# One conditioning row, an affine map on ScalarE, modulation tiles one step ahead, and the last modulation tiles kept out of the lent slots

## The chip, the cores and the metric

The kernel runs on the 8 cores of one Trainium2 chip. Each core has TensorE (PE, with PEld for its weight loads), VectorE (DVE), ScalarE (ACT), GpSimd (POOL) and SyncE (SP), and 16 DMA engines that move data between HBM and the on-chip memory SBUF. The metric is the device time of the slowest core in microseconds (us). The time before is 700.84 us, the median of three runs (698.8 to 702.2).

## The reference, cut to what matters

The model is a short encoder of two layers over 1024 tokens of width 1024: a gated linear recurrence (HGRN2) and then sliding-window attention, each with an MLP. Before every sub-layer the stream is normalised and modulated by a vector `c`, one per sequence. What the change touches is the first of these:

```
c_act = silu(c)
sh1, sc1, g1, sh2, sc2, g2 = split(c_act @ ada_w[0] + ada_b[0], 6)
h = (x * rsqrt(mean(x*x) + EPS) * norm_mix[0]) * (1 + sc1) + sh1
proj = h @ w_in            # then the recurrence, the MLP, the second layer
```

With `m = norm_mix[0]`, `r` the reciprocal root and `s = c_act @ ada_w` without bias, `h` is `x * r` times a gain plus a shift per channel: gain `m * (1 + b_sc + s_sc)`, shift `b_sh + s_sh`. All 14 modulation vectors of the program are such products; 14 x 8 = 112 tiles of 128 x 1024 weights are multiplied by `c_act` and summed along their rows.

## The kernel before, in words

Channels lie on the 128 partitions, in KT = 8 groups `k`; tokens lie along the free dimension. Each engine has its own instruction list, written out by hand; they meet in semaphores alone. A DMA is issued in the order of the list that issues it: SP issues inputs, first modulation tiles and weights, POOL all later modulation tiles.

Products are made of two-part operands. A weight unit (128 x 1024) lands in a slot of `raw`, ScalarE writes its rounded part `w_hi` (`hi_upto`, L578) and VectorE the rest `w_lo` (`lo_upto`, L979); an activation has the same two parts, `h[:, k, 0]` (high, L608 of ScalarE) and `h[:, k, 1]` (low, L1061 of VectorE). TensorE adds high x high, high x low and low x high.

**The prologue.** SP loads `cact`, a 128-row copy of `c` (L490), then `x_all` in eight transfers (L492), the columns of constants, and the first 16 modulation tiles with four weight units among them (`first_ada`, L468; `unit`, L477). ScalarE applies Silu to `cact` (L583) and squares `x_all` (L591) into four buffers. VectorE adds pairs of squares (L1036), TensorE sums them over the partitions with a matrix of ones, ScalarE makes the root of each half of the tokens by Ln and Exp (`first_root`, L599 to L604), VectorE refines it (`first_refine`, L1042, L1046).

**The loop over k.** For each k VectorE multiplies two modulation tiles by `cact` and sums (`ada_tile`, L986), adds the bias (L997), forms the gain (L1000), writes `x_all = x * gain * root` (`scaled`, L1053), splits a weight unit at some k (L979) and, when ScalarE has written the high part `h = x_all + shift` (L608), writes the low part (`first_lo`, L1061). TensorE does 24 matmuls for each k into the eight banks of the first gates, `f0`: 16 that need the high part and 8 that need the low. For k = 0 these go in halves of the tokens. The units after `f0` are `i0`, `f1`, `i1` (up to unit 15) and then `q` (16 to 23), `g`, and so on.

**The modulation ring.** Tiles 16 to 111 go through a ring of `ADA_SLOTS` = 3 own slots (`ada_raw`) and, for the tiles before `ADA_BEFORE` = 92, `LENT` = 3 more that belong to `raw` (`raw[4]` to `raw[6]`). POOL issues the DMA of a tile (L546) when VectorE has summed the tile that had its slot before. Which slot it is says `ada_slot`. The weight units up to 15 use `raw` slots 0 to 3 alone; units 20, 21 and 22 are the first in the lent ones, and `unit` makes SP wait until VectorE has summed the last modulation tile of that slot. SP's list is in order, so unit 21 and all later ones are behind unit 20. In the last value stage (`i1`) VectorE sums tiles 85 to 88, splits units 16 to 18 (`lo_upto`), sums tiles 89 to 91, and then starts the query stage: `log_f_lo` (L1215), `both` (L1147) and the split of units 20 and 21.

Of the kernel before, what the change touches and what calls it, by code (L numbers as in the profile page):

```python
# [17 lines left out]
P = 128  # L18
CORES = 8
T = 1024  # L20
D = 1024
# [41 lines left out]
def ada_slot(t):  # L63
    return (t - ADA_FIRST) % (ADA_SLOTS + LENT) if t < ADA_BEFORE else (t - ADA_BEFORE) % ADA_SLOTS
# [79 lines left out]
def build(nc, xT, weights, ada, cbc_in, cols, consts_in, spans_in, masks_in, fin_in, out):  # L144
# [3 lines left out]
    with ctx:  # L148
        def sb(name, shape, dt=f32):
            return ctx.enter_context(nc.sbuf_tensor(name, shape, dt))  # L150
# [27 lines left out]
        stat = sb("stat", [P, 8, 16])  # L178
        ZONE_KB = 62
# [13 lines left out]
        q_all, z_all = sq_all[:, 1, :], sq_all[:, 2, :]  # L193
# [127 lines left out]
        def col(name, i=0, n=1):  # L321
            return vecs[:, COLS[name] + i:COLS[name] + i + n]
# [4 lines left out]
        def mod(v, k=0, n=1):  # L327
            return modv[:, KT * v + k:KT * v + k + n]
# [136 lines left out]
        def _(eng):  # L465
# [24 lines left out]
            eng.dma_start(cact[:, 0, :], cbc_in).then_inc(tables_in, 16)  # L490
# [3 lines left out]
            for a in range(ADA_FIRST):  # L494
                if a == 10:
                    eng.dma_start(consts[:, :], consts_in).then_inc(const_in, 16)
                if a == 14:
                    eng.wait_ge(sq_sum, KT // 2 + 1)
                if a in (2, 4, 8, 12):
                    unit((2, 4, 8, 12).index(a))  # L500
                first_ada(a)
# [64 lines left out]
        def _(eng):  # L566
# [16 lines left out]
            eng.activation(cact[:, 0, :], cact[:, 0, :], ACT.Silu).then_inc(c_done, 1)  # L583
# [8 lines left out]
            eng.preload_act_table_set("natural_log_exp_and_others")  # L592

            def first_root(i):

                half = slice((1 - i) * BANK, (2 - i) * BANK)
                y, at = rb_all[:, half], 4 * i
# [6 lines left out]
                eng.activation(z_all[:, half], y, ACT.Copy, scale=-0.5 / D).then_inc(rs0_step, 1)  # L604
# [13 lines left out]
            for k in range(1, KT):  # L618
                eng.wait_ge(first_mod, 2 * k + 1)
# [351 lines left out]
        def _(eng):  # L971
# [18 lines left out]
            def first_modulation(k):  # L990

                eng.wait_ge(first_in[k], 32)
                for v in range(2):
                    ada_tile(2 * k + v, v * KT + k)
                eng.wait_ge(ada_done, 2 * k + 2)
                of_k = lambda ap: ap.rearrange("p (v k) -> p v k", k=KT)[:, :, k]
                eng.tensor_tensor(of_k(mod(SH1, 0, 2 * KT)), of_k(ada_sum[:, 0:2 * KT]), of_k(col("adab", 0, 2 * KT)),  # L997
                                  ALU.add).then_inc(first_mod, 1)
                eng.wait_ge(first_mod, 2 * k + 1)
                eng.scalar_tensor_tensor(out=gain[:, 0, k:k + 1], in0=mod(SC1, k), scalar=1.0, in1=col("mix0", k),  # L1000
                                         op0=ALU.add, op1=ALU.mult).then_inc(first_mod, 1)
# [30 lines left out]
            for i in range(KT // 2):  # L1032
                a = 2 * i % 4
                for v, half in enumerate((slice(BANK, T), slice(0, BANK)) if i == 3 else (slice(0, T),)):
                    eng.wait_ge(sq_done, 2 * i + 2 + v)
                    eng.tensor_tensor(sq_all[:, a, half], sq_all[:, a, half], sq_all[:, a + 1, half], ALU.add).then_inc(sq_sum, 1)  # L1036

            def first_refine(i):

                half = slice((1 - i) * BANK, (2 - i) * BANK)  # L1040
                eng.wait_ge(rs0_step, 4 * i + 3)
                eng.scalar_tensor_tensor(out=q_all[:, half], in0=bank[i], scalar=D * EPS, in1=q_all[:, half],  # L1042
                                         op0=ALU.add, op1=ALU.mult).then_inc(rb_done, 1)
                eng.wait_ge(rs0_step, 4 * i + 4)
                eng.wait_ge(rb_done, 2 * i + 1)
                eng.scalar_tensor_tensor(out=rb_all[:, half], in0=q_all[:, half], scalar=3.0 * D, in1=z_all[:, half],  # L1046
# [9 lines left out]
            eng.wait_ge(c_done, 1)  # L1056
            eng.wait_ge(cols_in, 16)
            def first_lo(k, at, half=slice(0, T)):

                eng.wait_ge(hhi_done, at + 1)  # L1060
                eng.scalar_tensor_tensor(out=h[:, k, 1, half], in0=x_all[:, k, half], scalar=mod(SH1, k),  # L1061
                                         in1=h[:, k, 0, half].bitcast(f32), op0=ALU.add, op1=ALU.subtract)\
                   .then_inc(h_ready, 1)

            first_modulation(0)
            first_refine(0)
            scaled(0, slice(BANK, T))
            lo_upto(0)
            first_refine(1)
            scaled(0, slice(0, BANK))  # L1070
            first_lo(0, 0, slice(BANK, T))
            first_lo(0, 1, slice(0, BANK))
            for k in range(1, KT):
                first_modulation(k)
                scaled(k)
                lo_upto((None, 0, 1, 1, 2, 2, 3, 3)[k])
                first_lo(k, k + 1)
# [399 lines left out]
        def _(eng):  # L1477
# [4 lines left out]
            eng.wait_ge(ones_set, 1)  # L1482
            for i in range(KT // 2):
# [24 lines left out]
            for g in range(GROUPS):  # L1508
# [14 lines left out]
                if g == 0:  # L1523

                    for k in range(KT):
# [3 lines left out]
                        if k == 0:  # L1529
                            for half in (range(0, 4), range(4, TILES)):  # L1530
                                i = half[0] // 4
                                eng.wait_ge(hhi_done, i + 1)
                                eng.wait_ge(hi_done, 1)
                                for n in half:
                                    j = tile_at(n)
                                    mm(gate_bank(g, n), h[:, 0, 0, j * P:(j + 1) * P], wh, True, False, True)
                                eng.wait_ge(lo_done, 1)
                                for n in half:
                                    j = tile_at(n)
                                    mm(gate_bank(g, n), h[:, 0, 0, j * P:(j + 1) * P], wl, False, False, True)  # L1540
# [6 lines left out]
                        eng.wait_ge(hhi_done, k + 2)  # L1547
# [538 lines left out]
```

## Time and profile before

| | |
|---|---|
| median of the runs | 700.84 us (698.8 to 702.2) |
| the profiled execution | 698.0 us |
| its span on the slowest core, core 2 | 696.2 us |
| spans of the eight cores | 690.4 to 696.2 us |
| mean granted TensorE clock, dies 0 and 1 | 0.968, 0.968 |

The span is the time from the first to the last instruction of a core; the execution's own time is 1.8 us more. Busy times are sums of instructions, not time on a critical path. The rows that are used are of core 2.

### The profile page before, as it was taken

How to read it: one execution, taken by the hardware profiler on the slowest of the kernel's cores; microseconds unless marked ns; L12 is line 12 of the kernel's file. 1: busy time of each engine (PE TensorE's matmuls, PEld its weight loads, DVE VectorE, ACT ScalarE, POOL GpSimd, SP SyncE). 2: the span in 40 equal slices, each digit the busy share in tenths (PEclk: the TensorE clock that was granted, in tenths of full speed). 3: DMA queues.
4: the chain of work that ended last, by engine and by line, in shares of the span. 5: the costliest groups of instructions: out<-in, count | busy, mean ns of one | idle time of the engine just before them, and what ended most of it. 6: DMA issues, size and time to landing. Idle time of an engine off the chain costs nothing.

```text
span 696.2 us, 9446 instructions; the slowest of 8 cores (690.4 to 696.2 us)
## 1 busy us (share of the span) xinstructions
PE 630.8 (91%) x3480; PEld 543.4 (78%) x3480; DVE 562.1 (81%) x871; ACT 383.0 (55%) x565; POOL 73.2 (11%) x124
## 2 busy tenths in 40 slices
PE   3589999999999969899887999999998987999895
PEld 1367778887778869898787999999997775777774
DVE  1789778869996854798785999988988896888895
ACT  4622674344621356732464666645457767877783
POOL 0001011303323210000030000011410000000000
PEclk9899999999999988999997999999998998999999
DMA  8995646889999986412352798799994997699930
GB/s 262 336 333 195 184 148 228 235 292 281 305 307 330 329 268 217 132 51 88 109 159 85 229 309 278 256 299 336 332 319 154 295 336 245 209 322 326 310 102 30
DMA packets 45630, 166.43 MB, mean 239 GB/s; under 512 B 4960, under 2 KB 5088, under 8 KB 45584
## 3 DMA queue, kind: packets, MB, share of 16 engines
q1 hardware_dynamic: 31280, 113.91, 50.9%
q0 software_dynamic: 14160, 51.65, 23.5%
q8 instruction: 28, 0.46, 0.3%
q10 hardware_dynamic: 144, 0.26, 0.1%
q14 instruction: 18, 0.15, 0.1%
HBM read 165.28 MB, written 0.52 MB: 238 GB/s over the span
## 4 chain that ended last, share of the span: by engine, by line
PE 36%; issue 27%; DVE 21%; DMA 9%; ACT 4%; SPq 1%; POOL 0%; POOLq 0%; ACTq 0%; DVEq 0%
PE bank L1479 36%; DMA raw<-in_ada 4%; DVE ada_raw L986 3%; DVE w_lo L979 3%; DVE raw L986 3%; DMA raw<-in_weights 2%; DMA ada_h<-in_ada 2%; DVE x_all L1053 2%; DVE e_b L1161 1%; DVE ada_h L986 1%; ACT h L608 1%; DVE h L1061 1%; DMA ada_raw<-in_ada 1%; DVE bank L1094 1%; ACT w_hi L578 1%
## 5 line engine op out<-in xcount | busy, mean ns | idle before, releaser
L979 DVE TENSOR_TENSOR w_lo<-raw,w_hi 128x1024 fp32r<-128x1024 f32 x176 | 211.6, 1224 | 38.1 <-ACT w_hi L578 37.7
L578 ACT ACTIVATE w_hi<-raw 128x1024 fp32r<-128x1024 f32 x176 | 184.1, 1058 | 77.9 <-DMA raw<-in_weights 38.9
L1479 PE MATMUL bank<-w_hi,h 128*128 128x512 f32 x640 | 207.1, 405 | 14.7 <-ACT h L608 12.6
L1479 PEld LDWEIGHTS bank<-w_hi,h 128*128 128x128 f32 x640 | 120.1, 191 | 48.0 <-ACT h L608 16.6
L1479 PE MATMUL bank<-w_lo,h 128*128 128x512 f32 x320 | 125.6, 396 | 0.0
L1479 PE MATMUL bank<-hl,w_hi 128*128 128x384 f32 x288 | 88.4, 377 | 7.0 <-DVE hl L1301 6.5
L986 DVE CUSTOM_DVE_ANT_0 ada_raw<-ada_raw,cact 128x1024 f32<-128x1024 f32 x62 | 74.9, 1233 | 8.6 <-DMA ada_raw<-in_ada 8.5
L1479 PE MATMUL bank<-hl,w_lo 128*128 128x192 f32 x288 | 74.3, 258 | 0.0
L1479 PE MATMUL bank<-hid,w_hi 128*128 128x384 f32 x256 | 72.9, 359 | 0.0
L1479 PEld LDWEIGHTS bank<-w_lo,h 128*128 128x128 f32 x320 | 61.1, 191 | 13.4
L1479 PE MATMUL bank<-hid,w_lo 128*128 128x192 f32 x256 | 64.1, 250 | 0.0
L1479 PEld LDWEIGHTS bank<-hl,w_hi 128*128 128x128 f32 x288 | 56.9, 198 | 8.9 <-issue 7.2
L1479 PEld LDWEIGHTS bank<-hl,w_lo 128*128 128x128 f32 x288 | 58.1, 202 | 0.0
L546 POOL DMA_DIRECT2D ada_raw<-in_ada x59 | 31.8, 539 | 248.8 <-DVE ada_sum L986 248.8
L1479 PEld LDWEIGHTS bank<-hid,w_lo 128*128 128x128 f32 x256 | 48.9, 191 | 0.0
L1479 PE MATMUL bank<-h,w_hi 128*128 128x384 f32 x128 | 41.3, 387 | 7.5 <-DVE qg L1147 7.5
L1479 PEld LDWEIGHTS bank<-hid,w_hi 128*128 128x128 f32 x256 | 48.0, 188 | 0.0
L986 DVE CUSTOM_DVE_ANT_0 raw<-raw,cact 128x1024 f32<-128x1024 f32 x37 | 44.4, 1219 | 3.0 <-DMA raw<-in_ada 3.0
L1479 PE MATMUL bank<-w_hi,hid 128*128 128x512 f32 x128 | 40.1, 394 | 2.4 <-DVE w_lo L979 2.4
L683 ACT ACTIVATE v_ring<-bank 128x512 f32<-128x512 f32 x12 | 7.1, 595 | 49.5 <-PE bank L1479 49.5
L1479 PE MATMUL bank<-h,w_lo 128*128 128x192 f32 x128 | 33.6, 263 | 0.0
L1479 PEld LDWEIGHTS bank<-h,w_hi 128*128 128x128 f32 x128 | 25.9, 203 | 8.5 <-DVE qg L1147 8.3
(237 smaller groups left out, 944.2 us busy)
## 6 DMA issues: line engine op xcount, KB each, us to landing
raw<-in_weights SPq DMA_DIRECT2D x176, 512.0 KB, 7.5
ada_raw<-in_ada POOLq DMA_DIRECT2D x59, 512.0 KB, 7.3
raw<-in_ada POOLq DMA_DIRECT2D x37, 512.0 KB, 7.1
x_all<-in_xT SPq DMA_DIRECT2D x8, 512.0 KB, 10.9
ada_h<-in_ada SPq DMA_DIRECT2D x8, 512.0 KB, 17.8
raw_h<-in_weights SPq DMA_DIRECT2D x1, 2560.0 KB, 14.7
ada_raw<-in_ada SPq DMA_DIRECT2D x3, 512.0 KB, 18.0
ada_raw<-in_weights SPq DMA_DIRECT2D x1, 1536.0 KB, 19.1
```

The lines of the kernel that those rows point to most:

```text
L546: eng.dma_start(ada_place(t), ada[t]).then_inc(ada_in[ada_slot(t)], 16)
L578: eng.activation(w_hi[:, v % SPLIT, :], raw_place(v), ACT.Copy).then_inc(hi_done, 1)
L608: eng.activation(h[:, k, 0, half], x_all[:, k, half], ACT.Identity, bias=mod(SH1, k)).then_inc(hhi_done, 1)
L683: eng.activation(value_tile(n, gc), value_bank(g, n), ACT.Copy).then_inc(v_done, 1)
L979: eng.tensor_tensor(w_lo[:, v % SPLIT, :], raw_place(v), w_hi[:, v % SPLIT, :].bitcast(f32), ALU.subtract).then_inc(lo_done, 1)
L986: eng.tensor_tensor_reduce(out=ada_place(a), in0=ada_place(a), in1=cact[:, 0, :], scale=1.0, scalar=0.0, op0=ALU.mult, op1=ALU.add, accum_ ...
L1053: eng.scalar_tensor_tensor(out=x_all[:, k, half], in0=x_all[:, k, half], scalar=gain[:, 0, k:k + 1], in1=rb_all[:, half], op0=ALU.mult, op ...
L1061: eng.scalar_tensor_tensor(out=h[:, k, 1, half], in0=x_all[:, k, half], scalar=mod(SH1, k), in1=h[:, k, 0, half].bitcast(f32), op0=ALU.add ...
L1094: eng.tensor_tensor(z, z, f, ALU.subtract).then_inc(lnk_done, 1)
L1161: ins = eng.tensor_tensor(spans4[:, :, :, side, :], spans4[:, :, :, side, :], src[:, :, :, side, :], ALU.mult)
L1479: return eng.matmul(o, a, b, start=start, stop=stop, skip_group_check=loose)
```

## The change

- SP loads one row of `c` instead of 128. ScalarE applies Silu to this row, TensorE multiplies it by a row of ones into two banks (128 rows of copies), ScalarE copies these into `cact`. The table set with Ln and Exp is loaded between, and no longer after the squares.
- The root is left without the factor -0.5/D (one Copy less per half, L604); the factor goes into two small arrays, `mix_scaled` and `mix_base`, which VectorE makes once.
- VectorE's `scaled` is a plain product of `x_all` and the root (no gain). The gain and the shift are made by ScalarE in two ACTIVATEs on one column (`first_modulation`), and applied by ScalarE in two passes: one writes the high part of `h`, one writes the full result over `x_all`. VectorE's low part is their plain difference.
- VectorE's order in the loop: `scaled(k+1)` and the two modulation tiles of k+1 come before `first_lo(k)`.
- ScalarE makes both roots before it splits the first weight unit. TensorE's k = 0 does all high x high products, then all high x low ones.
- `ada_slot`: the last three tiles before `ADA_BEFORE`, 89 to 91, go to the three own slots. The last tiles of the lent slots are now 83, 84 and 85.

```diff
 def ada_slot(t):
-    return (t - ADA_FIRST) % (ADA_SLOTS + LENT) if t < ADA_BEFORE else (t - ADA_BEFORE) % ADA_SLOTS
+    return (t - ADA_BEFORE) % (ADA_SLOTS + LENT) if t < ADA_BEFORE - ADA_SLOTS else (t - ADA_BEFORE) % ADA_SLOTS
...
-            eng.dma_start(cact[:, 0, :], cbc_in).then_inc(tables_in, 16)
+            eng.dma_start(cact[0:1, 0, :], cbc_in[0:1, :]).then_inc(tables_in, 16)
...
-            eng.activation(cact[:, 0, :], cact[:, 0, :], ACT.Silu).then_inc(c_done, 1)
+            eng.activation(cact[0:1, 0, :], cact[0:1, 0, :], ACT.Silu).then_inc(c_done, 1)
+            eng.preload_act_table_set("natural_log_exp_and_others")
+            eng.wait_ge(c_done, 2)
+            eng.activation(cact[:, 0, :], banks2[1][:, :], ACT.Copy).then_inc(c_done, 1)
...
+            def first_modulation(k):
+
+                eng.wait_ge(first_mod, 2)
+                eng.wait_ge(ada_done, 2 * k + 2)
+                eng.activation(mod(SH1, k), ada_sum[:, k:k + 1], ACT.Identity, bias=col("adab", k))
+                eng.activation(gain[:, 0, k:k + 1], ada_sum[:, KT + k:KT + k + 1], ACT.Identity,
+                               bias=mix_base[:, k:k + 1], scale=mix_scaled[:, k:k + 1]).then_inc(first_mod, 1)
+                eng.wait_ge(first_mod, k + 3)
 
             def first_hi(k, half=slice(0, T)):
 
-                eng.activation(h[:, k, 0, half], x_all[:, k, half], ACT.Identity, bias=mod(SH1, k)).then_inc(hhi_done, 1)
+                eng.activation(h[:, k, 0, half], x_all[:, k, half], ACT.Identity, bias=mod(SH1, k),
+                               scale=gain[:, 0, k:k + 1]).then_inc(hhi_done, 1)
+                eng.activation(x_all[:, k, half], x_all[:, k, half], ACT.Identity, bias=mod(SH1, k),
+                               scale=gain[:, 0, k:k + 1]).then_inc(hhi_done, 1)
...
             first_root(0)
+            first_root(1)
             hi_upto(0)
-            first_root(1)
-            eng.wait_ge(first_mod, 1)
+            first_modulation(0)
...
             def scaled(k, half=slice(0, T)):
 
-                eng.wait_ge(first_mod, 2 * k + 2)
-                eng.scalar_tensor_tensor(out=x_all[:, k, half], in0=x_all[:, k, half], scalar=gain[:, 0, k:k + 1],
-                                         in1=rb_all[:, half], op0=ALU.mult, op1=ALU.mult).then_inc(xn_done, 1)
+                eng.tensor_tensor(x_all[:, k, half], x_all[:, k, half], rb_all[:, half], ALU.mult).then_inc(xn_done, 1)
...
-            first_modulation(0)
             first_refine(0)
             scaled(0, slice(BANK, T))
-            lo_upto(0)
             first_refine(1)
             scaled(0, slice(0, BANK))
-            first_lo(0, 0, slice(BANK, T))
-            first_lo(0, 1, slice(0, BANK))
-            for k in range(1, KT):
-                first_modulation(k)
-                scaled(k)
-                lo_upto((None, 0, 1, 1, 2, 2, 3, 3)[k])
-                first_lo(k, k + 1)
+            lo_upto(0)
+            for k in range(KT):
+                if k < KT - 1:
+                    scaled(k + 1)
+                    first_ada_tile(2 * k + 2)
+                    first_ada_tile(2 * k + 3)
+                if k == 0:
+                    first_lo(0, 0, slice(BANK, T))
+                    first_lo(0, 1, slice(0, BANK))
+                else:
+                    first_lo(k, k + 1)
+                if k % 2 and k < KT - 1:
+                    lo_upto((k + 1) // 2)
...
+            eng.wait_ge(c_done, 1)
+            for c in range(2):
+                ins = mm(bank[2 + c], ones_m[0:1, :], cact[0:1, 0, c * BANK:(c + 1) * BANK], True, True)
+            ins.then_inc(c_done, 1)
```

## Rows read from the trace of the kernel before

**Rows 1.** The page, busy us (share of the span) xinstructions.
```profile
PE 630.8 (91%) x3480; PEld 543.4 (78%) x3480; DVE 562.1 (81%) x871; ACT 383.0 (55%) x565; POOL 73.2 (11%) x124
```

**Rows 2.** The stretches view: stretch, us, busy by engine, granted clock, DMA share, GB/s.
```profile
28.00:35.00 7.00, 5.56 (x14) 4.41 (x15) 6.73 (x10) 2.03 (x4) 0.00 (x0) 0.54 1.01 340
...
148.00:160.00 12.00, 12.00 (x55) 9.93 (x54) 9.62 (x17) 9.12 (x15) 2.70 (x5) 1.00 0.79 237
...
200.00:241.00 41.00, 41.00 (x208) 34.12 (x208) 32.73 (x60) 6.43 (x10) 12.87 (x24) 1.00 1.00 328
...
260.00:267.00 7.00, 6.78 (x23) 6.37 (x24) 3.31 (x5) 3.49 (x7) 0.00 (x0) 0.53 0.94 321
```

**Rows 3.** The chain that ended last, 6 to 140 us: start, us, what.
```profile
6.76 16.69 DMA ada_h<-in_ada
...
46.56 1.14 DVE ada_h L986
...
48.88 0.17 DVE modv L997
...
49.28 1.30 DVE x_all L1053
...
50.66 1.16 ACT h L608
...
51.84 1.28 DVE h L1061
...
78.11 55.45 PE bank L1479 x254
```

**Rows 4.** The timeline, 9 to 30 us: start, us, engine, line, tiles [idle before].
```profile
9.61 1.06 ACT L591 ACTIVATE sq_all<-x_all 128x1024 f32<-128x1024 f32 x1 [2.01 <-DMA x_all<-in_xT]
...
12.07 6.33 PE L1479 MATMUL bank<-sq_all,ones_m 128*128 128x512 f32 x8 [12.07 <-DVE sq_all L1036]
...
22.18 0.69 ACT L599 ACTIVATE rb_all<-bank,eps 128x512 f32<-128x512 f32 x1 [0.26 <-PE bank L1479]
...
26.31 0.68 DVE L1042 SCALAR_TENSOR_TENSOR sq_all<-bank,sq_all 128x512 f32<-128x512 f32 x1
...
29.44 2.08 PE L1479 MATMUL bank<-w_hi,h 128*128 128x512 f32 x4 [6.50 <-ACT h L608]
```

**Rows 5.** The same view, TensorE at k = 1 and 2.
```profile
38.73 0.50 PE L1479 MATMUL bank<-w_hi,h 128*128 128x512 f32 x1 [1.17 <-ACT h L608]
...
45.29 0.50 PE L1479 MATMUL bank<-w_hi,h 128*128 128x512 f32 x1 [0.83 <-ACT h L608]
...
49.05 1.98 PE L1479 MATMUL bank<-w_hi,h 128*128 128x512 f32 x8
```

**Rows 6.** Groups by line and form, 24 to 78 us.
```profile
L979 DVE TENSOR_TENSOR w_lo<-raw,w_hi 128x1024 fp32r<-128x1024 f32 x4 | 4.9, 1218 | 0.0
...
L608 ACT ACTIVATE h<-x_all,modv 128x1024 fp32r<-128x1024 f32 x7 | 8.0, 1149 | 34.5 <-DVE x_all L1053 34.5
```

**Rows 7.** The timeline, 203 to 261 us.
```profile
203.85 0.33 SPq L512 DMA_DIRECT2D spans_raw<-in_spans  x1
...
231.90 1.22 DVE L986 CUSTOM_DVE_ANT_0 ada_raw<-ada_raw,cact 128x1024 f32<-128x1024 f32 x1 [0.17 <-DMA ada_raw<-in_ada]
...
239.79 1.23 DVE L986 CUSTOM_DVE_ANT_0 ada_raw<-ada_raw,cact 128x1024 f32<-128x1024 f32 x1
...
247.89 14.33 SPq L477 DMA_DIRECT2D raw<-in_weights  x10
...
248.21 0.76 DVE L1215 TENSOR_TENSOR lf_split<-lf,lf_split 128x256 fp32r<-128x256 f32 x2 [0.34 <-ACT lf_split L752]
...
254.60 1.06 ACT L578 ACTIVATE w_hi<-raw 128x1024 fp32r<-128x1024 f32 x1 [5.90 <-DMA raw<-in_weights]
...
260.23 0.69 PE L1479 MATMUL bank<-h,w_hi 128*128 128x384 f32 x1 [5.76 <-DVE qg L1147]
```

**Rows 8.** DMA issues, 205 to 235 us: KB each, median us to landing.
```profile
ada_raw<-in_ada POOLq DMA_DIRECT2D x9, 512.0 KB, 7.8
```

More of the change, by code:

```diff
@@ L178, in build @@
         stat = sb("stat", [P, 8, 16])
+        mix_scaled, mix_base = stat[:, 0, 0:KT], stat[:, 1, 0:KT]
         ZONE_KB = 62
@@ L499, in _ @@
                 if a in (2, 4, 8, 12):
-                    unit((2, 4, 8, 12).index(a))
+                    unit(a // 4)
                 first_ada(a)
@@ L591, in _ @@
                     eng.activation(sq_all[:, k % 4, half], x_all[:, k, half], ACT.Square).then_inc(sq_done, 1)
-            eng.preload_act_table_set("natural_log_exp_and_others")
             def first_root(i):
                 half = slice((1 - i) * BANK, (2 - i) * BANK)
-                y, at = rb_all[:, half], 4 * i
+                y, at = rb_all[:, half], 3 * i
                 eng.wait_ge(sums_done, i + 1)
@@ L618, in _ @@
             for k in range(1, KT):
-                eng.wait_ge(first_mod, 2 * k + 1)
+                first_modulation(k)
                 eng.wait_ge(xn_done, k + 2)
@@ L988, in ada_tile, with first_ada_tile @@
                                          accum_out=ada_sum[:, column:column + 1]).then_inc(ada_done, 1)
[L990 to L1001, printed above, removed]
+            def first_ada_tile(a):
+                eng.wait_ge(first_in[a // 2], 32)
+                ada_tile(a, a % 2 * KT + a // 2)
             def modulations(n):
@@ L1036, in _ @@
                     eng.tensor_tensor(sq_all[:, a, half], sq_all[:, a, half], sq_all[:, a + 1, half], ALU.add).then_inc(sq_sum, 1)
+            eng.wait_ge(cols_in, 16)
+            eng.tensor_scalar(mix_scaled, col("mix0", 0, KT), -0.5 / D, None, ALU.mult).then_inc(first_mod, 1)
+            eng.wait_ge(first_mod, 1)
+            eng.scalar_tensor_tensor(out=mix_base, in0=col("adab", KT, KT), scalar=1.0, in1=mix_scaled,
+                                     op0=ALU.add, op1=ALU.mult).then_inc(first_mod, 1)
+            eng.wait_ge(c_done, 3)
+            first_ada_tile(0)
+            first_ada_tile(1)
             def first_refine(i):
                 half = slice((1 - i) * BANK, (2 - i) * BANK)
-                eng.wait_ge(rs0_step, 4 * i + 3)
+                eng.wait_ge(rs0_step, 3 * i + 3)
                 eng.scalar_tensor_tensor(out=q_all[:, half], in0=bank[i], scalar=D * EPS, in1=q_all[:, half],
                                          op0=ALU.add, op1=ALU.mult).then_inc(rb_done, 1)
-                eng.wait_ge(rs0_step, 4 * i + 4)
                 eng.wait_ge(rb_done, 2 * i + 1)
-                eng.scalar_tensor_tensor(out=rb_all[:, half], in0=q_all[:, half], scalar=3.0 * D, in1=z_all[:, half],
+                eng.scalar_tensor_tensor(out=rb_all[:, half], in0=q_all[:, half], scalar=3.0 * D, in1=rb_all[:, half],
                                          op0=ALU.subtract, op1=ALU.mult).then_inc(rb_done, 1)
@@ L1529, in _ @@
                         if k == 0:
[L1530 to L1540, printed above, removed]
+                            eng.wait_ge(hi_done, 1)
+                            for n in range(TILES):
+                                if n % 4 == 0:
+                                    eng.wait_ge(hhi_done, n // 2 + 1)
+                                j = tile_at(n)
+                                mm(gate_bank(g, n), h[:, 0, 0, j * P:(j + 1) * P], wh, True, False, True)
+                            eng.wait_ge(lo_done, 1)
+                            for n in range(TILES):
+                                j = tile_at(n)
+                                mm(gate_bank(g, n), h[:, 0, 0, j * P:(j + 1) * P], wl, False, False, True)
                             for half in (range(0, 4), range(4, TILES)):
```

12 lines of the change are left out of this document (4 added, 8 removed).

## The prediction, made before the changed kernel was run

> **What bounds the kernel now.** I read the page first: TensorE is busy for 91% of the span and VectorE for 81% [rows 1], so what counts is where TensorE waits, and on whom. Then I read the two regions that the diff touches: the loop over k (28 to 84 us) and the hand-over from the value stage to the query stage (232 to 267 us).
>
> In the loop the chain that ended last doesn't lie on TensorE. One step of it is VectorE's two modulation tiles, 2 x 1.14, bias 0.17, gain as much, `scaled` 1.30, then ScalarE's high part 1.16, then VectorE's low part 1.28, and with the gaps between them this repeats every 6.57 us (k = 1 starts at 38.73 and k = 2 at 45.29; k = 7 at 78.11, and 39.38 is 6 x 6.56) [rows 3, 5]. TensorE works from 45.29 to 49.05 + 1.98 = 51.03 and then waits 0.83 us for ScalarE's high part. Its own pace is (1.98 - 0.39)/7 = 0.227 us a matmul, 0.39 being one alone, so 24 of them take 5.45 us. ScalarE is idle for 34.5 us of that region, each time for VectorE's `scaled` [rows 6]. So VectorE and ScalarE work by turns on one chain, and the step is 1.11 us longer than TensorE needs.
>
> At the hand-over TensorE stands still for 5.76 us up to 260.23. Its list waits for `both(1)` on VectorE, which stands behind the split of units 20 and 21, and unit 20 was only issued at 247.89, when tile 91 had been summed; ScalarE waited 5.90 us for it [rows 7]. Behind the stop the granted clock is 0.53 for 7 us, the lower level of 1.2 GHz for most of it [rows 2].
>
> **The change, part by part.** *(a) The conditioning row.* 512 KB less ahead of everything else, at some 340 GB/s 1.6 us [rows 2]; the tiles of k = 0, which landed at 6.76 + 16.69 = 23.45 [rows 3], land at about 21.9. ScalarE now does Silu, a table load of about 1.3 and, behind TensorE, a Copy of about 1.06. TensorE's two products with the ones are like the sums of squares, eight records in 6.33 us there, each product two records, so 3.2 for the two at this early stage [rows 4]. Silu at about 3.0 to 4.1, products to 7.4, Copy to 8.7 (estimate). The second square waited for `x_all` until 9.61 [rows 4]; the squares, of 1.06 each, now start at 8.7 with two pieces landed, and the fourth is done at the old time within 0.5 us. I take the sums as ready when they were, 22.2, -2 to +1. The table load that stood ahead of Ln was hidden, so its move gives nothing.
>
> *(b) The start of the loop.* VectorE sums the tiles of k = 0 first, 21.9 to 24.3, refines half 1 from 24.5 instead of 26.31 [rows 4], and `scaled` of that half is done at 26.6. ScalarE meanwhile: both roots 22.2 to 26.2 (three operations of 0.69 or a little less a half), unit 0's high part to 27.3, two one-column ACTIVATEs (0.25 each, estimated from the 0.17 of VectorE's small ones [rows 3] and the fixed part of ScalarE's larger ones; 0.15 to 0.5), high part of half 1 to 28.6. TensorE starts near 28.7 instead of 29.44. VectorE goes on: refine 0 and `scaled` to 28.8, split of unit 0 to 30.0, `scaled(1)` to 31.2, tiles of k = 1 to 33.6, two half low parts to 34.9. TensorE's last eight matmuls of k = 0 can begin at 34.3; 16 before them at the low clock that this stretch shows (0.54 over 28 to 35 [rows 2], 0.45 a matmul) end at about 35, so k = 0 ends near 37.0 and k = 1, whose high part was ready at 35.3, starts there, not at 38.73 [rows 5]: 1.7 us.
>
> *(c) The steady step.* VectorE per k: `scaled` as a plain product 1.15 to 1.22, (the nearest row is the split of a unit, same form, 1218 ns [rows 6]), two tiles 2.30, low part the same 1.15 to 1.22, half a split 0.6. Together 5.2 to 5.35, under TensorE's 5.45. Bias and gain, 0.34, go to ScalarE, whose step becomes 0.5 + 2 x 1.2 + 0.5 = 3.4. That ScalarE's high part now takes a scale column as well isn't shown at this size; between 1.15 (no cost) and 1.3. The chain of one k is no longer closed: tiles of k+1 are summed while ScalarE does k. By the order above, low part k is ready at 39.6, 45.5, 50.2, 56.1, 60.8, 66.7 for k = 1 to 6, and TensorE asks for it 3.6 us into its step, at 40.6, 46.1, 51.5, 57.0, 62.4, 67.9. Margins are 0.6 to 1.6 us, so TensorE runs through: six steps save 1.11 each, 6.7 us. If every VectorE operation took the old 1.28, its step would be 5.5 and half of a us would be lost in all; what is late next is VectorE, not ScalarE. The DMAs keep up: tiles 2k, 2k+1 land some 17 us after issue as the first did [rows 3]; the last were issued by 34 us, land by 53, and are wanted from 57 on.
>
> (b) and (c) make 8.4, less 0.2 for the fill: the loop ends at 75.5 instead of 83.7. From 78.11 the chain before lies on TensorE alone for 55 us [rows 3], so it moves whole. Later the modulation tiles fill the DMA engines (share 1.00 over 200 to 241), but their issue hangs on VectorE, and at 148 to 160 the share was 0.79 [rows 2]: nothing there is tied to the start of the program, and the stream moves too. I carry **8.2 us**, bounds 5 (steps of 5.9) to 10 (sums 2 us earlier).
>
> *(d) The lent slots.* Told in the times of before. Unit 20 now waits for tile 83, whose sum began at 231.90, so it is issued at 233.4, 14.5 us earlier; 21, 22 and 23 follow by 237. In return tile 89 waits for tile 86 instead of 83, 90 for 87, 91 for 88 (its sum began at 239.79) [rows 7]. The price depends on how the units share the DMA engines with tiles 86 to 88. A transfer of 512 KB is 1.6 us at the full rate, and takes 7.8 to land in this region [rows 8].
> - If transfers finish in the order of issue, tiles 86 to 88 are on time, 89 to 91 are issued at 238.2 to 241.3 and land by 246, 247.5, 249. VectorE is at `log_f_lo` at 250.3 instead of 248.21; units 20 and 21 have long landed; TensorE's stop shrinks to about 1.3 us at 249.3, the product after the second span sums starts at 255.9 instead of 260.23, and the clock stays up: 4.3 + 3.3 (half of 6.6 us at 1.2 GHz) = 7.6 us.
> - If both queues share evenly, tiles 86, 87, 88 land at 238, 241, 244.4, the split of units 16 to 18 ends at 249.1 and tile 91 at 252.7. The stop moves ahead of the first span sums, 249.4 to 253.2, and the product in question starts at 258.5: 1.7 us, plus 3.3 if the clock stays up.
>
> The Trainium skill, page DMA: Bandwidth & Descriptors, section Queues, rings and completion order, says that each DMA engine goes round the queue rows that have work, a packet at a time. That speaks for the second case, and by it the part is worth 1.7 to 5.0. No row of the trace before settles it.
>
> The four units also have a floor: should tile 91 come later by their whole 6.3 us beyond the first case, the part costs 2 us. I take **3.5 us**, bounds -2 to 7.6.
>
> Sum: 8.2 + 3.5 = 11.7. The profiled execution took 698.0 (span 696.2), so it becomes 686.3 (span 684.5); it lay 2.8 below the median of the runs, 700.84, and by that median the forecast is **689.1 us**.
>
> **The rivals.**
> - *A, the lent slots give nothing.* The stop only changes place and the clock falls all the same; 8.2 + 0 less up to 2: about 693.5. For it: the even sharing, and a stop of 3.8 us ahead of the span sums. Against: units 20 to 23 have landed when they are wanted.
> - *B, VectorE stays the bound of the loop.* Steps of 6.1 instead of 5.45, as margins of 0.6 us are thin: 1.7 + 6 x 0.45 = 4.4, and nothing from (d): 696.4. Against: 5.35 is the dearest sum that the rows allow.
> - *C, the gain is given back in the stage with DMA share 1.00.* Were the tile stream bound by bytes from the start of the program, (a) to (c) would end in longer waits of VectorE before 248, leaving 0 to 2 us: 699.5. Against: the share of 0.79 before it, and TensorE busy for 41.0 of 41 us there.
> - *D, slower: the clock.* TensorE's k = 0 now has one more place to wait (low parts at 34.3). If the clock stayed at 1.2 GHz for the following steps, each would take 24 x 0.45 = 10.9 instead of 5.45. Two such steps eat 10.9, three 16.4: 700.84 - 11.7 + 16.4 = 705.5. It decides at the third. Against: before, too, TensorE began after 6.5 us of idleness, and the clock was back by 35 us [rows 2, 4, 5].
> - *E, the change doesn't do what it says:* unit 20 still late by another wait of SP (it stands behind the spans' load, issued at 203.85 [rows 7]). That is A in size.
>
> **How the numbers follow.** Forecast (gain 8.5 to 14) 0.54; A with E 0.27; B 0.08; C 0.07; D 0.04. A measurement of this kernel can tell about 0.5%, 3.5 us, from no change, so the border is 697.3. Forecast, A and three quarters of B are faster: 0.87. C and the rest of B: 0.09. D: 0.04. The range is the forecast's 687 to 692.5, widened to A's and most of B's, and downwards by 2.5 for sums that come earlier and for the first case of (d): 684.5 to 696.5.
>
> **What would show it.** Right: TensorE starts of k = 2 to 7 are 5.5 us apart and the wait of L1479 for L608 is near nothing; the last of the loop ends near 75.5; `x_all` on VectorE at 1.2; unit 20 issued some 14 us before tile 91 is summed; no wait of ScalarE for `raw` in the query stage, and a shorter stop of TensorE there. Wrong: steps of 6 us or more with VectorE busy (B); tiles 87 to 91 waited for by more than 5 us in all (A); clock under 0.6 beyond 40 us (D); new waits of VectorE for tiles at 150 to 230 (C).

## The result, and the profile after

The changed kernel takes **691.11 us**, the median of 10 runs (689.17 to 692.88), against 701.23 (698.8 to 703.26, 10 runs) for the kernel before: a ratio of 0.986, 95% interval 0.9841 to 0.9879, or 10.1 us less. The forecast was 689.1 with a range of 684.5 to 696.5. The profiled execution took 690.2 us (span 688.4, core 5), where the prediction's sum gave 686.3 for it.

The time of a run is that of its slowest core, and which core that is changes from run to run. Steadier is the mean of the eight spans of a run: about 694.9 us for the kernel before, 686.0 after, 8.9 us less. Both figures are used below, and it is said which. On one chip most executions of every kernel, that of before too (726.95 us there in the median), took longer at a lower granted clock, so the ratios below leave such executions out, and row_only, order_back and hold, which were timed there, were timed again on other chips.

Read the page of the changed kernel beside [rows 1] first (busy us, share of the span, instructions):

```profile
PE 632.8 (92%) x3484; PEld 546.1 (79%) x3484; DVE 557.7 (81%) x857; ACT 397.4 (58%) x589; POOL 73.3 (11%) x124
```

TensorE's busy time hardly moved (630.8 before, 632.8 after), while the span is 7.8 us shorter: idle time went, 65.4 us down to 55.6. ScalarE has 14 us more to do and VectorE 4 us less.

Now the timeline of core 5: the prologue and the loop over k, then the hand-over (start, us, engine, line, tiles; in brackets the idle time before the first of the row and what ended it):

```profile
2.21 1.05 ACT L584 ACTIVATE cact<-cact 1x1024 f32<-1x1024 f32 x1 [0.18 <-DMA cact<-in_cbc]
...
3.41 3.75 PE L1491 MATMUL bank<-cact,ones_m 1*128 1x512 f32 x4 [3.41 <-ACT cact L584]
...
7.19 1.02 ACT L587 ACTIVATE cact<-bank 128x1024 f32<-128x1024 f32 x1 [2.63 <-PE bank L1491]
...
21.55 0.69 ACT L602 ACTIVATE rb_all<-bank,eps 128x512 f32<-128x512 f32 x1 [2.11 <-PE bank L1491]
...
22.25 1.23 DVE L1000 CUSTOM_DVE_ANT_0 ada_h<-ada_h,cact 128x1024 f32<-128x1024 f32 x1 [1.73 <-DMA ada_h<-in_ada]
...
27.86 3.86 PE L1491 MATMUL bank<-w_hi,h 128*128 128x512 f32 x8 [5.55 <-ACT h L619]
31.52 2.60 PE L1491 MATMUL bank<-w_lo,h 128*128 128x512 f32 x8
33.96 2.35 PE L1491 MATMUL bank<-w_hi,h 128*128 128x512 f32 x9
...
39.56 2.20 PE L1491 MATMUL bank<-w_hi,h 128*128 128x512 f32 x9
...
45.00 2.25 PE L1491 MATMUL bank<-w_hi,h 128*128 128x512 f32 x9
...
66.82 2.20 PE L1491 MATMUL bank<-w_hi,h 128*128 128x512 f32 x9
...
224.03 29.28 SPq L478 DMA_DIRECT2D raw<-in_weights  x10
...
232.89 1.22 DVE L1000 CUSTOM_DVE_ANT_0 ada_raw<-ada_raw,cact 128x1024 f32<-128x1024 f32 x1 [2.50 <-DMA ada_raw<-in_ada]
...
240.94 1.23 DVE L1000 CUSTOM_DVE_ANT_0 ada_raw<-ada_raw,cact 128x1024 f32<-128x1024 f32 x1 [2.20 <-DMA ada_raw<-in_ada]
...
244.16 1.22 DVE L1000 CUSTOM_DVE_ANT_0 ada_raw<-ada_raw,cact 128x1024 f32<-128x1024 f32 x1 [1.98 <-DMA ada_raw<-in_ada]
...
245.31 0.75 DVE L1227 TENSOR_TENSOR lf_split<-lf,lf_split 128x256 fp32r<-128x256 f32 x2
...
245.88 2.79 PE L1491 MATMUL bank<-spans,lf_split 128*128 128x512 f32 x6 [6.61 <-DVE lf_split L1227]
...
253.37 0.34 PE L1491 MATMUL bank<-h,w_hi 128*128 128x384 f32 x1
```

**The loop** [rows 4, 5]. A row of nine matmuls with `w_hi` is the eight low parts of one k and the first matmul of the next. They stand at 39.56, 45.00 and 66.82, and that is 5.45 us a step, TensorE's own pace. No row of TensorE's matmuls between 27.86 and the loop's end has idle time in brackets. Eight matmuls into a row the next k begins: k = 1 at about 35.9 (38.73 before), k = 7 at 66.82 + 8 x 0.227 = 68.6 (78.11 before, [rows 3]). So 2.8 us were won up to k = 1, and 9.5 up to k = 7; the medians over the eight cores say the same (35.95 against 38.73, and 68.66 against 78.12).

**The hand-over** [rows 7]. SP issues unit 20 at 224.03, long before the last tiles, as meant. The stop of TensorE is still there and has changed its place and its cause: 6.61 us on this core, 5.56 in the median of the eight (4.66 to 6.61), for `lf_split`, which stands on VectorE behind tile 91. The three rows of `ada_raw` at 232.89, 240.94 and 244.16 (tiles 88, 90 and 91) wait for their DMAs by 2.50, 2.20 and 1.98 us.

The stretches view of the same core (stretch, us, busy by engine, granted clock, DMA share, GB/s), beside [rows 2]:

```profile
28.00:35.00 7.00, 7.00 (x20) 5.09 (x21) 6.97 (x11) 3.51 (x6) 0.00 (x0) 0.66 1.00 341
148.00:160.00 12.00, 12.00 (x51) 9.14 (x50) 11.86 (x22) 5.87 (x11) 4.23 (x8) 1.00 0.93 266
200.00:241.00 41.00, 39.26 (x217) 34.17 (x215) 27.43 (x48) 13.05 (x20) 9.14 (x17) 1.00 1.00 332
240.00:245.00 5.00, 0.00 (x0) 0.00 (x0) 2.08 (x3) 0.36 (x1) 0.54 (x1) 0.94 1.03 343
245.00:250.00 5.00, 4.12 (x12) 3.69 (x13) 3.60 (x7) 1.29 (x3) 1.96 (x3) 0.50 0.92 271
250.00:255.00 5.00, 5.00 (x30) 4.80 (x29) 1.92 (x3) 3.13 (x8) 0.00 (x0) 0.87 0.82 273
```

TensorE does nothing from 240 to 245, and for the five us after the stop the granted clock is 0.50, the lower level of 1.2 GHz. Before, that stretch lay at 260 to 267 [rows 2].

The groups by line and form, 24 to 76 us (instructions, busy us, mean ns, idle before), beside [rows 6]:

```profile
L993 DVE TENSOR_TENSOR w_lo<-raw,w_hi 128x1024 fp32r<-128x1024 f32 x8 | 9.5, 1216 | 0.0
L619 ACT ACTIVATE h<-x_all,modv,gain 128x1024 fp32r<-128x1024 f32 x7 | 8.7, 1246 | 0.2
L621 ACT ACTIVATE x_all<-x_all,modv,gain 128x1024 f32<-128x1024 f32 x7 | 8.6, 1230 | 0.0
L1070 DVE TENSOR_TENSOR h<-x_all,h 128x1024 fp32r<-128x1024 f32 x7 | 8.5, 1217 | 2.0 <-ACT x_all L621 2.0
L1065 DVE TENSOR_TENSOR x_all<-x_all,rb_all 128x1024 f32<-128x1024 f32 x7 | 8.5, 1215 | 0.0
...
L613 ACT ACTIVATE gain<-ada_sum,stat 128x1 f32<-128x1 f32 x8 | 3.0, 372 | 0.0
...
L612 ACT ACTIVATE modv<-ada_sum,vecs 128x1 f32<-128x1 f32 x8 | 2.3, 293 | 13.2 <-DVE ada_sum L1000 13.2
```

VectorE's two passes are now plain two-operand forms of 1.22 us, as forecast. ScalarE's high part with a scale column takes 1246 ns; without one it took 1149 [rows 6]. The Trainium skill, page ScalarE: Activation LUTs, section What ACT_TABLE_LOAD costs, says that each [128,1] pointer operand adds about 93 ns; the 97 ns between these two rows agree with it, the 79 between the two one-column rows (293 and 372) nearly.

### The profile page after: what moved, and what is told of

The parts are those of the page before. It is cut to its first block, busy times and chain, and to the rows that moved or that the text cites. A ratio compares the mean times of both kernels' runs of the same rounds, so it can differ in the third digit from the quotient of the medians.

```text
span 688.4 us, 9467 instructions; the slowest of 8 cores (684.5 to 688.4 us)
## 1 busy us (share of the span) xinstructions
PE 632.8 (92%) x3484; PEld 546.1 (79%) x3484; DVE 557.7 (81%) x857; ACT 397.4 (58%) x589; POOL 73.3 (11%) x124
## 4 chain that ended last, share of the span: by engine, by line
PE 30%; issue 27%; DVE 11%; DMA 7%; ACT 2%; POOL 0%; POOLq 0%; DVEq 0%; ACTq 0%
PE bank L1491 30%; DMA ada_raw<-in_ada 7%; DVE w_lo L993 2%; DVE ada_raw L1000 2%; DVE e_b L1173 1%; DVE raw L1000 1%; DVE a_own L1213 1%; ACT w_hi L579 1%; DVE y_b L1291 0%; DVE bank L1106 0%; DVE lf_ring L1103 0%; DVE lf_ring L1123 0%; DVE s_o L1201 0%; DVE qg L1159 0%; DVE a_halo L1219 0%
## 5 line engine op out<-in xcount | busy, mean ns | idle before, releaser
L1000 DVE CUSTOM_DVE_ANT_0 ada_raw<-ada_raw,cact 128x1024 f32<-128x1024 f32 x63 | 76.7, 1233 | 12.3 <-DMA ada_raw<-in_ada 12.1
L1491 PE MATMUL bank<-hid,w_hi 128*128 128x384 f32 x256 | 74.3, 364 | 0.0
L1491 PE MATMUL bank<-h,w_hi 128*128 128x384 f32 x128 | 39.3, 372 | 2.4 <-DVE qg L1159 2.4
L1491 PEld LDWEIGHTS bank<-w_hi,hid 128*128 128x128 f32 x128 | 23.6, 188 | 7.8 <-DVE w_lo L993 3.1
```

Of the source, the lines that this page charges most:

```text
L1000: eng.tensor_tensor_reduce(out=ada_place(a), in0=ada_place(a), in1=cact[:, 0, :], scale=1.0, scalar=0.0, op0=ALU.mult, op1=ALU.add, accum_ ...
L1491: return eng.matmul(o, a, b, start=start, stop=stop, skip_group_check=loose)
```

## The experiments

Every ratio is to the kernel before. "The mean of the cores" is the mean of the eight spans.

### Slots: the new slot map taken back, and alone

slots_back is the changed kernel with the old `ada_slot`; slots_only is the kernel before with the new one. The line exchanged:

```
-    return (t - ADA_BEFORE) % (ADA_SLOTS + LENT) if t < ADA_BEFORE - ADA_SLOTS else (t - ADA_BEFORE) % ADA_SLOTS
+    return (t - ADA_FIRST) % (ADA_SLOTS + LENT) if t < ADA_BEFORE else (t - ADA_BEFORE) % ADA_SLOTS
```

Expected of slots_back:

> The changed kernel with the old ada_slot: tiles 89 to 91 again in the ring of six, units 20 to 22 again behind tile 91. Theory 1 (the lent slots give nothing: the stop of TensorE at the hand-over only moves ahead of the first span sums and the clock falls all the same): the same time as the changed kernel within 1.5 us, so 690 to 692, ratio to the kernel before 0.986; in its trace TensorE works through the first span sums, stops some 6 us behind the second ones for unit 20, and VectorE reaches log_f_lo some 7 us earlier than in the changed kernel. Rival (the forecast's 3.5 us are in there): slower than the changed kernel by 2 to 6 us, 693 to 697.

Measured: 690.46 us, ratio 0.9876 (0.985 to 0.990) to the kernel before; mean of the cores 685.8, where the whole change has 686.0. Expected of slots_only:

> The kernel before with the new ada_slot alone. Theory 1: within 1.5 us of the kernel before, ratio 0.998 to 1.002, with tiles 88 to 91 waited for by VectorE (some 8 us in all) and TensorE's stop ahead of the first span sums. Rival: faster by 3.5 us or more, ratio 0.995 or less.

Measured: 700.09 against 699.88, ratio 1.0005 (0.9984 to 1.0027). Taken away or put in alone, the slot map moves nothing that can be measured, so the whole gain comes from the other parts of the change, which are in the prologue. The timelines say how it comes to nothing. With the old map, in the changed kernel (core 1):

```profile
253.00 0.69 PE L1491 MATMUL bank<-h,w_hi 128*128 128x384 f32 x1 [7.00 <-DVE qg L1159]
```

With the new map alone, in the kernel before (core 0):

```profile
247.25 1.23 DVE L986 CUSTOM_DVE_ANT_0 ada_raw<-ada_raw,cact 128x1024 f32<-128x1024 f32 x1 [0.34 <-DMA ada_raw<-in_ada]
...
250.02 1.22 DVE L986 CUSTOM_DVE_ANT_0 ada_raw<-ada_raw,cact 128x1024 f32<-128x1024 f32 x1 [1.54 <-DMA ada_raw<-in_ada]
...
254.07 1.23 DVE L986 CUSTOM_DVE_ANT_0 ada_raw<-ada_raw,cact 128x1024 f32<-128x1024 f32 x1 [2.81 <-DMA ada_raw<-in_ada]
...
255.22 0.75 DVE L1215 TENSOR_TENSOR lf_split<-lf,lf_split 128x256 fp32r<-128x256 f32 x2
```

There tiles 89, 90 and 91 are summed at 247.25, 250.02 and 254.07, and `log_f_lo` comes at 255.22 instead of 248.21 [rows 7]; TensorE's stop, 6.43 us, ends with it at 255.79. Either map costs one stop and then about 6 us at the lower clock: the old one because unit 20 is late (4.5 to 7.4 us over the cores of slots_back, 5.6 in the median), the new one because tile 91 is (4.4 to 6.8, median 6.3, in slots_only). One core of slots_back also stops for 1.69 us ahead of the span sums.

### Does the sharing of the DMA engines make tile 91 late?

hold, hold_b and hold_c are one kernel: the changed one, but SP keeps unit 20 and those behind it back until tile 88 has been summed, so that tiles 86 to 88 have the DMA engines to themselves.

```
-                    eng.wait_ge(ada_done, last + 1)
+                    eng.wait_ge(ada_done, max(last + 1, HOLD))   # HOLD = 89
```

> The changed kernel, but SP holds unit 20 and all behind it until tile 88 is summed, so that the units' DMAs run beside tiles 89 to 91 alone and no longer beside 86 to 88. If the queues share the DMA engines evenly: VectorE's waits for tiles 86 to 88 fall from about 3.6 us to under 1.5, it reaches log_f_lo some 3 us earlier, the stop ahead of the first span sums is 3 to 4 us instead of 6.6, and the whole is 1 to 4 us faster than the changed kernel, 687 to 690, ratio 0.980 to 0.985. Rival (what makes 89 to 91 late is only that they are issued later, behind tiles 86 to 88): the same stop of 6 to 7 us, the same time.

> The same kernel as hold (SP holds unit 20 and all behind it until tile 88 is summed), timed on another chip. Even sharing: stop of 3 to 4 us ahead of the first span sums, 687 to 690, ratio 0.980 to 0.985. Rival: the same stop of 6 to 7 us and the changed kernel's time.

> The same kernel as hold and hold_b, timed once more beside defer_hold. By the spans of hold_b's undisturbed cores (679.9 to 686.4) against the changed kernel's (684.5 to 688.4): 2 to 5 us faster than the changed kernel, 686 to 689, ratio 0.979 to 0.984. Rival: the changed kernel's 691, ratio 0.986 or more.

hold took 709.58 us and gave no ratio. hold_b measured 692.03 us, ratio 0.9845 (0.9772 to 0.9917), hold_c 688.86 us, ratio 0.9837 (0.9802 to 0.9872); the mean of the cores in hold_c is 683.5, 2.5 under the change. Core 0 of hold_b:

```profile
230.81 13.02 SPq L479 DMA_DIRECT2D raw<-in_weights  x9
...
234.11 1.22 DVE L1001 CUSTOM_DVE_ANT_0 ada_raw<-ada_raw,cact 128x1024 f32<-128x1024 f32 x1
...
239.03 1.23 DVE L1001 CUSTOM_DVE_ANT_0 ada_raw<-ada_raw,cact 128x1024 f32<-128x1024 f32 x1 [2.55 <-DMA ada_raw<-in_ada]
...
240.75 2.79 PE L1492 MATMUL bank<-spans,lf_split 128*128 128x512 f32 x6 [2.13 <-DVE lf_split L1228]
```

This core, the fastest of the eight, flatters the hold. Over all cores the stop is 2.1 to 5.8 us in hold_b and 1.5 to 6.5 in hold_c, in the median 4.24 and 3.69 against 5.56 under the change, and the sum of tile 91 begins 1.0 and 1.9 us earlier. The times from issue to landing, in the median of the cores, say what the hold does. Under the change tile 88 took 10.4 us, tiles 89, 90 and 91 took 8.5, 8.1 and 8.4. In hold_b tile 88 took 7.8, as before the change, and 89 took 3.8, so the early units do take the tiles' place on the DMA engines; but tile 91, issued 2.9 us earlier, took 10.2, beside the seven units that SP issues within 4 us of it.

So tile 91 is late for two reasons. With the old map (slots_back) it was issued at 228.47 and landed at 236.03. With the new one it has to wait for the sum of tile 88: that alone makes the issue 4.3 us later (232.81 in hold_b), and the late tile 88 another 2.9 (235.74 under the change). Its own time to landing is only 0.8 us longer than with the old map. The hold takes away the second reason and gives part of it back. The interval of the ratio overlaps with that of the change; only the mean of the cores tells the two apart.

### Taking tile 91 off the path

defer keeps the new map and sums tiles 89 to 91 in the query stage, one behind each low part, instead of in a row ahead of `log_f_lo`:

```
-    ... (3, 4, 4, 4, 4, 4, 4, 3)), ...
+    ... (3, 4, 4, 4, 4, 4, 4, 0)), ...
+ADA_QUERY = (0, 1, 1, 1, 0, 0, 0, 0)
                 lo_upto(PARTS["q"] + i + SPLIT)
+                modulations(ADA_QUERY[i])
```

> The changed kernel, but tiles 89 to 91 are summed by VectorE in the query stage (one each after the products of i = 1, 2, 3) and no longer ahead of log_f_lo. If the stop at the hand-over is VectorE standing at tiles whose DMAs share the engines with units 20 to 23, and nothing else: TensorE's stop of 6.6 us shrinks to under 1 us and the stretch at 1.2 GHz behind it goes: 6 + 3 = 9 us, at least 6 kept to the end, so 682 to 685, ratio 0.973 to 0.978. Rival (units 20 and 21 or the split of units 16 to 18 are late too, or the DMA engines are the bound): a stop of 3 us or more stays and the gain is under 4 us, 687 to 691.

Measured: **681.37 us** (680.12 to 682.1), ratio 0.9738 (0.9713 to 0.9762), 8.8 us under the change by the mean of the cores. Its timeline and stretches, core 6:

```profile
239.71 0.76 DVE L1228 TENSOR_TENSOR lf_split<-lf,lf_split 128x256 fp32r<-128x256 f32 x2 [0.92 <-ACT lf_split L767]
...
240.85 1.52 PE L1493 MATMUL bank<-spans,lf_split 128*128 128x512 f32 x6
```

```profile
240.00:245.00 5.00, 5.00 (x33) 4.69 (x32) 3.80 (x7) 4.70 (x9) 0.00 (x0) 1.00 0.98 311
245.00:250.00 5.00, 5.00 (x32) 4.70 (x31) 4.03 (x6) 3.77 (x8) 0.54 (x1) 1.00 0.98 306
```

`log_f_lo` is 5.6 us earlier, the span sums start without idle time in front (they take 1.52 us here and 2.79 after a stop), and on no core does the granted clock fall there. The stop, 5.56 us in the median, and what the clock is short of its full level in the 15 us behind it, 2.65 us in the median, make 8.2 (an estimate from the traces of the change); 8.8 was gained. This is the best of the kernels run. It needs the new map: with the old one unit 20 would wait for tile 91, which would now be summed behind unit 20's own low part. That is argued from the order of the lists; the kernel wasn't run.

defer_hold adds a hold until tile 86 to it (`HOLD = 87`):

> The kernel defer with units 20 to 23 held by SP until tile 86 is summed, so that tiles 84 to 88 land sooner. If TensorE's remaining small waits in the query stage hang on tile 88 or its followers, 1 to 2 us faster than defer (679 to 681); if not, the same as defer within 1 us, ratio 0.972 to 0.976. Rival: units 20 and 21 are now late for the query stage and a stop of 2 us or more comes back: 683 to 686.

Measured: 682.71 us, ratio 0.9779 (0.9723 to 0.9835), no better than defer; the mean of the cores is 678.2, against 677.2. No core has a stop at the hand-over, so the rival isn't there either. Once nothing on the path waits for the tiles, this order of the transfers gains nothing that was measured.

### What in the prologue makes the gain

order_only is the kernel before with the new order alone: VectorE sums the tiles of k+1 before the low part of k, everything else as it was.

```
-            for k in range(1, KT):
-                first_modulation(k)
-                scaled(k)
-                lo_upto((None, 0, 1, 1, 2, 2, 3, 3)[k])
-                first_lo(k, k + 1)
+            for k in range(KT):
+                if k < KT - 1:
+                    first_modulation(k + 1)
+                    scaled(k + 1)
...
+                    first_lo(k, k + 1)
+                if k % 2 and k < KT - 1:
+                    lo_upto((k + 1) // 2)
```

> The kernel before with the new order of VectorE alone: tiles, bias, gain and scaled of k+1 ahead of the low part of k; the gain and shift stay on VectorE, the row and the roots are as before. Theory: the step was a closed chain over two engines, and the order opens it; VectorE's own work is then the bound: 2 x 1.15 + 0.34 + 1.30 + 1.28 + 0.6 for half a split + gaps = 5.9 us a step instead of 6.57, so 6 x 0.65 = 4 us faster than the kernel before (ratio 0.993 to 0.996), starts of TensorE 5.9 to 6.0 us apart. Rival (the order is all of it, the affine map on ScalarE adds nothing): steps of 5.5 us and 6.5 to 8 us faster, ratio 0.989 to 0.991. Second rival (the order alone gives nothing as the high part of k now waits behind more of VectorE): steps of 6.5 us, ratio 1.000.

Measured: 695.59 us, ratio 0.9951 (0.9927 to 0.9975). TensorE on core 3:

```profile
37.50 2.34 PE L1483 MATMUL bank<-w_hi,h 128*128 128x512 f32 x9 [0.42 <-DVE h L1061]
...
49.70 2.33 PE L1483 MATMUL bank<-w_hi,h 128*128 128x512 f32 x9 [0.56 <-DVE h L1061]
...
61.23 2.33 PE L1483 MATMUL bank<-w_hi,h 128*128 128x512 f32 x9 [0.36 <-DVE h L1061]
...
72.76 2.37 PE L1483 MATMUL bank<-w_hi,h 128*128 128x512 f32 x9 [0.36 <-DVE h L1061]
```

Now it waits for the low part `h` on VectorE in every second step; the first two steps take 12.2 us, the next two pairs 11.53, so one takes 5.77 to 6.1. From k = 1 to k = 7 it is 35.3 us instead of 39.4, 4.1 less, or 0.7 a step, and the mean of the cores falls by 4.5. VectorE has become the bound, with passes of 1.28 us and the two small operations still its own.

order_back is the opposite: the whole change, but with VectorE in the old order. In place of the new loop it has:

```
+            first_lo(0, 0, slice(BANK, T))
+            first_lo(0, 1, slice(0, BANK))
+            for k in range(1, KT):
+                first_ada_tile(2 * k)
+                first_ada_tile(2 * k + 1)
+                scaled(k)
+                lo_upto((None, 0, 1, 1, 2, 2, 3, 3)[k])
+                first_lo(k, k + 1)
```

> The changed kernel with VectorE's old order in the loop (tiles and scaled of k after the low part of k-1), everything else as changed. Theory: the chain of one k is closed again, tiles 2.3 on VectorE, then 0.65 + 1.25 + 1.23 less overlaps on ScalarE, then the low part 1.15: steps of 6.3 to 6.8 us, TensorE waits about 1 us in each, and 6 to 8 us are lost against the changed kernel: 697 to 699, ratio 0.995 to 0.999. Rival (VectorE's shorter work is what made the step short): steps of 5.5 to 5.9 and under 3 us lost.

> The same kernel as order_back (the changed kernel with VectorE's old order in the loop), timed on another chip. Theory: steps of 6.3 to 6.8 us, 697 to 699, ratio 0.995 to 0.999. Rival: steps of 5.5 to 5.9 and under 3 us lost against the changed kernel.

Measured: 712.23, ratio 1.0038 (0.9975 to 1.0102), and again 701.93, ratio 0.9976 (0.9927 to 1.0026): nothing that can be measured is left of the gain (mean of the cores 696.7, against 696.2 for the kernel before in the same group of runs). The chain of waits on core 5 of the second (start, us, what) shows one step:

```profile
49.23 1.24 ACT h L619
50.47 1.14 ACT x_all L621
51.62 0.02 issue
51.64 1.23 DVE h L1070
52.87 1.14 DVE ada_raw L1000
54.00 0.01 DVE ada_sum L1000
54.01 1.14 DVE ada_raw L1000
55.15 0.01 DVE ada_sum L1000
55.15 1.15 DVE x_all L1065
```

The step is 7.15 us, once 7.45, on every core (TensorE starts at 43.84 and 51.00 on core 6), longer than the 6.57 of before and than anything expected. In the old order the chain is closed, and the affine map puts two ScalarE passes into it, 1.24 and 1.14, where one of 1.16 stood [rows 3]. So in the old order the map makes a step 0.6 longer, the new order alone makes it 0.7 shorter, and both together 1.1 shorter: with the tiles of k+1 in between, the second pass lies beside VectorE's work.

row_only is the kernel before with the conditioning row alone (one row loaded, two products with the ones, a Copy):

```
-            eng.dma_start(cact[:, 0, :], cbc_in).then_inc(tables_in, 16)
+            eng.dma_start(cact[0:1, 0, :], cbc_in[0:1, :]).then_inc(tables_in, 16)
...
-            eng.activation(cact[:, 0, :], cact[:, 0, :], ACT.Silu).then_inc(c_done, 1)
+            eng.activation(cact[0:1, 0, :], cact[0:1, 0, :], ACT.Silu).then_inc(c_done, 1)
+            eng.wait_ge(c_done, 2)
+            eng.activation(cact[:, 0, :], banks2[1][:, :], ACT.Copy).then_inc(c_done, 1)
...
```

> The kernel before with the conditioning row alone: one row loaded, Silu on it, TensorE's product with ones, Copy into cact. Theory: 0.5 MB less ahead of everything, so the tiles of k = 0 land 1.2 to 1.6 us earlier and the whole program shifts by 1 to 1.5 us, ratio 0.998. Rival (the new chain Silu, product, Copy delays the squares, which feed the root): no gain or up to 1 us slower, ratio 1.000 to 1.002.

> The same kernel as row_only (the kernel before with the conditioning row alone), timed on another chip. Theory: 1 to 1.5 us faster than the kernel before, ratio 0.998. Rival: ratio 1.000 to 1.002.

row_only measured 708.48 us, ratio 0.9889 (0.9797 to 0.998, from three executions); row_only_b 700.95, ratio 0.9928 (0.9873 to 0.9983). Both intervals are wide, and their middles are more than the trace has to show: over the eight cores the median start of the first tile is 22.85 (23.63 before, 22.28 under the whole change) and of TensorE's first matmul of the loop 28.70 (29.45 and 28.10). The row brings 0.75 us by the trace. How much more it brings to the time stays open.

At the start of k = 7, in the median of the cores, the order alone has brought 3.9 us, the row alone 0.8, and the whole prologue 8.6 to 9.5 (hold_b, and the changed kernel itself). What is left, about 4 to 5 us, belongs to the map on ScalarE in the new order, to the shorter root and to TensorE's new order at k = 0. No run has these three apart.

## Why the prediction came out as it did, step by step

- **(a) The row.** Forecast: tiles of k = 0 at 21.9 instead of 23.45, the sums unchanged. Measured over the cores: the first tile 1.35 us earlier, and Ln at 21.55 instead of 22.18 [rows 4]. In the other kernels with this prologue the first tile is only 0.5 to 1.0 us earlier, so part of the 1.35 is the luck of this execution. Silu began at 2.21, 0.8 us before the estimate; the products ended at 7.16 and the Copy at 8.21, within half a us of it; the two products took 3.75, not 3.2. The direction holds, but the sums came earlier than the value that I took.
- **(b) The start, forecast 1.7, measured 2.8.** This term was undersized. In the other kernels with this prologue k = 1 starts at 36.3 to 36.8 in the median of the cores, 1.9 to 2.4 us earlier than before. On core 5, 0.84 of the difference is TensorE's own start, 27.86 where 28.7 was worked out, mostly from the earlier sums. The rest is k = 0 itself, 8.0 us instead of 8.3: the granted clock over 28 to 35 was 0.66, and I had carried 0.54 over from [rows 2]. The sum on record doesn't come out either: 16 matmuls of 0.45 from 28.7 end at 35.9, not at about 35, and with eight more of 0.227 k = 1 would start at 37.7. By its own figures the term was 1.0.
- **(c) The step, forecast 5.45, measured 5.45.** The sum by engine held: 1.22 for the plain passes, no wait of TensorE inside the loop. (b) and (c) together were forecast at 8.2 us; k = 7 starts 9.5 us earlier, and the first transposes of the query stage start at 233.4 instead of 242.8 in the median of the cores, 9.4. The carry through 150 us of other work held as argued: the loss of rival C isn't there, though the DMA share at 148 to 160 rose from 0.79 to 0.93.
- **(d) The lent slots, forecast 3.5, measured nothing.** This is the step that failed. Of its two cases the even sharing was the true one: moved by the prologue's 9.4 us it had tiles 86, 87 and 88 landing at 228.6, 231.6 and 235.0, and they landed at 228.4, 231.0 and 234.2 in the median of the cores. It also had the stop in the right place and with the right start. Moved likewise, it gave 240.0 to 243.8; the trace has 239.3 to 245.9, the median of the cores 239.95 to 245.93. The stop's length was the error: 3.8 us worked out, 6.6 measured (5.56 in the median). What was sized too small is the way of tile 91. By that working it is issued when tile 88 has been summed, at about 236.2 in the new times, and is summed by 243.3, which leaves it some 6 us to land; it was issued at 234.43 and landed 9.7 us later (235.74 and 8.4 in the medians). The working had only units 20 to 23 beside the tiles. SP issued three more, 24 to 26, at 235.28, 236.42 and 237.56, as soon as units 16 to 18 were split; that they are what held tile 91 up is likely, but no run shows it by itself.
- **(d), what it costs.** The query product that starts at 260.23 before starts at 253.37, of which 9.4 are the prologue's, so the new map makes it 2.5 later where 1.7 earlier was forecast; slots_only has it 2.6 later than the kernel before, in the medians. The clock's share, forecast as 3.3, does come back by that product, since the slow stretch now lies ahead of it and not behind it, and it pays for the delay: 686.0 with the new map and 685.8 with the old, by the mean of the cores. My 3.5 lies within what the second case was said to be worth, 1.7 to 5.0, so the choice between the two cases isn't what went wrong. Between 224 and 238 us the engines moved 2.72 MB for the tiles' queue (q0) and 2.07 for the weights' (q1), and between 234 and 245 us 1.83 and 1.79:

```profile
q0 software_dynamic: 749, 2.72, 55.8%
q1 hardware_dynamic: 566, 2.07, 44.8%
```

  The Trainium skill, page DMA: Bandwidth & Descriptors, section Queues, rings and completion order, says that each DMA engine goes round the queue rows for which it has work. The trace agrees with it by these bytes.
- **The sum.** 11.7 was forecast for the profiled execution and 7.8 came; by the medians of the runs it was 10.1, by the mean of the cores 8.9. The prologue is under by 1.2, the slots over by 3.5. The two errors partly cancel, and the forecast's median owes its closeness to that: it is luck in that part.
- **The rivals.** A's mechanism is what happened at the hand-over: the stop only changed place, the clock fell all the same, and tiles 88 to 91 are waited for by 6.7 us, more than the 5 set as its sign. Its price of 693.5 missed only because the prologue gave more. The outcome is A with a larger prologue, and A with E had been given 0.27. B: under the whole change VectorE isn't the bound, but order_only shows B's picture, 5.9 a step in the mean. D: the clock over 28 to 35 rose, so it goes. E: unit 20 was not late.

## What to carry to other kernels

When a wait is removed by giving one transfer the slot of another, work out when the *other* transfer is then issued and who stands behind it: here a stop for a weight unit became a stop of the same length for a modulation tile, and of what was run only moving the tile's consumer off the path brought a clear gain (8.8 us more). Two edits to one closed chain of engines aren't additive: the affine map in the old order cost 0.6 us a step, the new order alone gave 0.7, and together they gave 1.1. Count the low clock behind a stop as part of its price. Here it was worth 2.4 to 2.7 us in the median, with either map and in either prologue, and nothing where the stop was gone, so two maps with like stops took the same time although the stops stood in different places.

## What the runs showed that was not expected

- The span sums, the same six matmuls, take 2.79 us after a stop of TensorE and 1.52 without one (granted clock 0.50 and 1.00).
- A one-column ACTIVATE takes 293 ns with one pointer operand and 372 with two: a fixed price some 0.1 to 0.2 above VectorE's 0.17 for the same work [rows 3], which made it right to move it only because ScalarE was idle.
- Weights and tiles on two DMA queues share the engines: tiles 88 to 91 landed 7.1 to 7.8 us after their issue before, and 8.1 to 10.4 after the change (medians of the cores), while the rate stayed at some 340 GB/s.
